# Output projection weights split in other memories and at other times, mixing bias as two float32r products

**Trace summary.** The page is one execution under the profiler, slowest core; times in us unless marked ns, Lnnn a source line. Parts: engine busy times, 40 slices in busy tenths (PEclk is TensorE's granted clock), DMA queues, the critical chain, the costliest instruction groups (busy, mean ns, idle before and its releaser), DMA issues.

```text
span 1593.4 us, 27017 instructions
## 1 busy us (share of the span) xinstructions
PE 1536.8 (96%) x11783; PEld 1251.8 (79%) x11783; DVE 1082.0 (68%) x1055; ACT 840.6 (53%) x806; POOL 118.4 (7%) x168
## 2 busy tenths in 40 slices
PE   6999999999799989999879999999999999999997
PEld 6998999999667779996667777777777777777674
DVE  5685455554535645313269888888988888888997
ACT  4443443333231422214157777777777777777775
POOL 2600000000100021124100000000000000000020
PEclk9999999999899999979879999999999999999999
DMA  8542575546234120014089999999999999999992
GB/s 271 157 141 74 141 235 160 159 117 174 62 116 132 53 55 4 21 22 133 27 301 378 399 383 395 377 376 372 375 376 377 368 378 378 382 372 380 378 388 99
DMA packets 249470, 377.94 MB, mean 237 GB/s; under 512 B 27401, under 2 KB 141305, under 8 KB 249058
## 3 DMA queue, kind: packets, MB, share of 16 engines
q1 hardware_dynamic: 243522, 366.80, 66.0%
q0 software_dynamic: 2032, 6.05, 1.2%
q10 hardware_dynamic: 3792, 3.30, 0.6%
HBM read 368.34 MB, written 7.78 MB: 236 GB/s over the span
## 4 chain that ended last, share of the span: by engine, by line
PE 93%; DVE 5%; ACT 1%; issue 1%; DMA 0%; ACTq 0%; DVEq 0%
PE bank L2314 46%; PE bank L1726 23%; PE bank L1842 6%; PE bank L1989 2%; PE bank L2236 1%; PE bank L1974 1%; PE bank L2245 1%; PE bank L2323 1%; PE bank L1779 1%; PE bank L2185 1%; PE bank L1776 1%; DVE wL L1512 1%; PE bank L2255 0%; PE bank L1865 0%; PE bank L2176 0%
## 5 line engine op out<-in xcount | busy, mean ns | idle before, releaser
L1512 DVE TENSOR_TENSOR wL<-ering,wH 128x2048 fp32r<-128x2048 f32 x264 | 603.6, 2289 | 86.9 <-ACT wH L1013 85.6
L1013 ACT ACTIVATE wH<-ering 128x2048 fp32r<-128x2048 f32 x264 | 505.9, 1917 | 148.2 <-PE bank L2314 148.1
L2314 PE MATMUL bank<-wH,xgH 128*96 128x512 f32 (+1 forms) x768 | 290.5, 378 | 1.4 <-DVE xgL L1519 1.4
L2314 PE MATMUL bank<-wH,xgL 128*96 128x512 f32 (+1 forms) x768 | 287.4, 374 | 0.0
L2314 PE MATMUL bank<-wL,xgH 128*96 128x512 f32 (+1 forms) x768 | 287.3, 374 | 0.0
L2314 PEld LDWEIGHTS bank<-wH,xgH 128*96 128x96 f32 x768 | 124.6, 162 | 44.1 <-DVE xgL L1519 1.7
L2314 PEld LDWEIGHTS bank<-wH,xgL 128*96 128x96 f32 x768 | 124.4, 162 | 44.1
L2314 PEld LDWEIGHTS bank<-wL,xgH 128*96 128x96 f32 x768 | 124.6, 162 | 41.6
L2314 PE MATMUL bank<-wH,hH 128*96 128x512 f32 x352 | 139.5, 396 | 0.3 <-DVE wL L1512 0.3
L2314 PE MATMUL bank<-wH,hL 128*96 128x512 f32 x352 | 138.3, 393 | 0.0
L2314 PE MATMUL bank<-wL,hH 128*96 128x512 f32 x352 | 137.9, 392 | 0.0
(11 more groups left out here) (388 smaller groups left out, 2441.3 us busy)
## 6 DMA issues: line engine op xcount, KB each, us to landing
ering<-m_w_gate SPq DMA_DIRECT2D x88, 1024.0 KB, 7.7
ering<-m_w_up SPq DMA_DIRECT2D x88, 1024.0 KB, 8.2
ering<-m_w_down SPq DMA_DIRECT2D x88, 1024.0 KB, 8.1
arena<-a_w_in SPq DMA_DIRECT2D x16, 1024.0 KB, 5.7
arena<-b_w_rkv SPq DMA_DIRECT2D x12, 1024.0 KB, 5.2
fring<-f_w_gate SPq DMA_DIRECT2D x11, 1024.0 KB, 5.3
fring<-f_w_up SPq DMA_DIRECT2D x11, 1024.0 KB, 5.4
fring<-f_w_down SPq DMA_DIRECT2D x16, 704.0 KB, 4.7
```

Source lines behind the costliest of these rows:

```text
L1013: s_.activation(wH[:, g % HRING, :], ering[:, g % MRING, :], ACT.Copy).then_inc(S["e_hi"], 1)
L1512: v.tensor_tensor(wL[:, g % HRING, :], ering[:, g % MRING, :], wH[:, g % HRING, :].bitcast(F32), ALU.subtract).then_inc(S["e_lo"], 1)
L2314: mm = t.matmul(dst, lhs[l], rhs[r], start=(start and m == 0), stop=(stop and m == 2), skip_group_check=True)
```

**Starting point.**

| what | value |
|---|---|
| median of 3 runs | 1597.78 us |
| profiled execution | 1595.48 us, span 1593.4 us |
| TensorE busy | 1536.8 us (96%) |
| VectorE busy | 1082.0 us (68%) |
| ScalarE busy | 840.6 us (53%) |
| chain that ended last | TensorE 93%, VectorE 5%, ScalarE 1% |
| mixing loop's matmul lines in that chain | L1779 1%, L1776 1% |

**Computes.**

```python
z = jax.nn.gelu(h @ w_in + b_in, approximate=False)     # w_in (1024, 4096)
u, v = jnp.split(z, 2, axis=-1)                         # 2048 each
v = _layernorm(v, ln_g, ln_b)
w_c = jnp.where(mask, w_s[:, :L, :L], 0)                # 8 groups of 128 x 128
mixed = jnp.einsum("gts,bcsgd->bctgd", w_c, vc) + b_s[:, :L].T[:, :, None]
out = u * mixed.reshape(bsz, t, A_WIDTH)
return out @ w_out, v                                   # w_out (2048, 1024)
```

**Patch.** The high part of output piece 0 now goes into the memory that held the token rows (outW1), free when those have been transposed, and is made on ScalarE after the 30th Gelu instead of after the 32nd. Piece 1 takes the memory that needs the whole input projection done. The low parts of pieces 1 and 2 are made at steps 4 and 9 of the mixing loop instead of before and behind it, and the high part of piece 2 at step 4. The bias is split once (ScalarE, ahead of the 29th Gelu, and VectorE, ahead of the first low part), and the float32 bias product becomes two float32r products. A few semaphores are merged to make room for two new ones.

```diff
@@ memories
+            onesR = sba("onesR", [P, P])
+            bsH, bsL = sba("bsH", [P, G, T]), sba("bsL", [P, G, T])
-        outW = [x.rearrange("p (k n) -> p k n", k=AC) for x in (outW0, outW1, outW2)]
+        outW = [x.rearrange("p (k n) -> p k n", k=AC) for x in (outW1, outW0, outW2)]
@@ ScalarE
             def o_w_high(c):
                 act.wait_ge(landed[c % RING], arrival[16 + c])
                 if c == 0:
+                    act.wait_ge(S["tr_ready"], 2 * DC + 2)
+                elif c < 3:
                     act.wait_ge(S["z_ready"], 32)
-                elif c == 1:
-                    act.wait_ge(S["tr_ready"], 2 * DC + 2)
-                elif c >= 3:
+                else:
                     act.wait_ge(S["ao_ready"], c - 2)
                 nc.scalar.activation(outW[c % 3], slot(c % RING, "p (k n) -> p k n", k=AC), ACT.Copy) \
                     .then_inc(S["f_hi"], 1)
 
+            nc.scalar.activation(onesR[:, :], ones[:, :], ACT.Copy)
...
+                if g_ == 28:
+                    act.wait_ge(S["v_norm"], 3)
+                    nc.scalar.activation(bsH[:, :, :], bsB, ACT.Copy).then_inc(S["bias_hi"], 1)
                 nc.scalar.activation(dst, banks[g_ % 4][:, 0:T], ACT.Gelu,
                                      bias=vcol("a_b_in", c)).then_inc(S["gelu_done"], 1)
                 if g_ + 3 < 32:
                     a_w_high(g_ + 3)
+                if g_ == 29:
+                    o_w_high(0)
...
-            o_w_high(0)
             o_w_high(1)
             for c in range(AC):
+                if c == 4:
+                    o_w_high(2)
                 act.wait_ge(S["mix_done"], c + 1)
                 nc.scalar.activation(vH[:, c, :], vP[:, c, :], ACT.Copy).then_inc(S["f_xh"], 1)
-            o_w_high(2)
@@ VectorE
+            dve.wait_ge(S["bias_hi"], 1)
+            v.tensor_tensor(bsL[:, :, :], bsB, bsH[:, :, :].bitcast(F32), ALU.subtract).then_inc(S["bias_lo"], 1)
             o_w_low(0)
-            o_w_low(1)
             dve.wait_ge(S["gelu_done"], 32)
             for c in range(AC + 1):
+                if c in (4, 9):
+                    o_w_low(1 + c // 9)
                 if c < AC:
...
-            o_w_low(2)
@@ TensorE
             pe.wait_ge(S["v_norm"], 3)
-            pe.wait_ge(S["v_rstd"], 3)
+            pe.wait_ge(S["bias_lo"], 1)
...
-                t.matmul(banks[c % 4][:, 0:T], ones[:, :], bsB[:, c // 2, :], start=True, stop=False, skip_group_check=True)
+                t.matmul(banks[c % 4][:, 0:T], onesR[:, :], bsH[:, c // 2, :], start=True, stop=False, skip_group_check=True)
+                t.matmul(banks[c % 4][:, 0:T], onesR[:, :], bsL[:, c // 2, :], start=False, stop=False, skip_group_check=True)
```

More of the change, by code:

```diff
@@ L98, in trunk_kernel @@
             inW01 = [sba(f"inW{i}", [P, 1024]) for i in range(2)]
-            sba("skip_a", [P, 256], F32)
+            onesR = sba("onesR", [P, P])
+            sba("skip_a", [P, 128], F32)
             vH, vL = sba("vH", [P, AC, T]), sba("vL", [P, AC, T])
-            sba("skip_b", [P, 23808], F32)
+            bsH, bsL = sba("bsH", [P, G, T]), sba("bsL", [P, G, T])
+            sba("skip_b", [P, 19200], F32)
             inW2 = sba("inW2", [P, 1024])
@@ L271, in trunk_kernel @@
         S = {}
-        for name in """const pool_order vec_in x_in ws_in wsS_in vec_ready tr_ready xt_ready sq_ready
-            norm_sum rms_ready rinv_ready h_ready f_hi f_lo f_xh f_xl sq_sum gr_ready ws_tr ws_copied ws_masked z_ready gelu_done
+        for name in """const pool_order vec_in x_in wsS_in vec_ready tr_ready xt_ready sq_ready
+            norm_sum rms_ready rinv_ready h_ready f_hi f_lo f_xh f_xl bias_hi bias_lo sq_sum gr_ready ws_tr ws_copied ws_masked z_ready gelu_done
             v_tr v_evac v_aggr std_ready v_rstd v_norm mix_ready mix_done ao_ready ffg_ready ffu_ready
@@ L279, in trunk_kernel @@
             s_done y_part y_ready y_done st_out nat_in q_out gn_mean gn_yc gn_sq gn_var
-            gn_root gn_add g_ready yg_ready wo_ready r_const zero_out outg_in r_logit r_chain r_exp r_e r_sel r_pos r_most xtk_dve
+            gn_root gn_add g_ready yg_ready wo_ready r_const edge_rows r_logit r_chain r_exp r_e r_sel r_pos r_most xtk_dve
             h_tr h_act h_dve e_sx e_ix e_it e_rows e_xtr e_xga e_xgd e_piece e_hi e_lo e_sg e_he e_htr e_hh e_hl e_ya e_yd
@@ L717, in _ @@
             for e in (LAST, E_):
-                pool.dma_start(Dy[CAP * e:CAP * e + 1, :], yS[0:1, :]).then_inc(S["zero_out"], 16)
+                pool.dma_start(Dy[CAP * e:CAP * e + 1, :], yS[0:1, :]).then_inc(S["edge_rows"], 16)
             pool.dma_start(outg[:, :], a["norm_out_g"].rearrange("(o n) -> o n", o=1).to_broadcast([P, D])) \
-                .then_inc(S["outg_in"], 16)
+                .then_inc(S["edge_rows"], 16)
             for c in range(DC):
@@ L724, in _ @@
             norm_add(3, tokens(B[9]))
-            pool.wait_ge(S["zero_out"], 32)
+            pool.wait_ge(S["edge_rows"], 48)
             pool.wait_ge(S["hrow_out"], 48)
@@ L774, in _ @@
                 at += n
-            act.dma_start(wsraw, a["a_w_s"][0].rearrange("g t s -> t g s")).then_inc(S["ws_in"], 16)
+            act.dma_start(wsraw, a["a_w_s"][0].rearrange("g t s -> t g s")).then_inc(S["vec2_in"], 16)
             act.wait_ge(S["const"], 7)
@@ L1657, in _ @@
             assert chain[0] == r_first
-            dve.wait_ge(S["outg_in"], 16)
+            dve.wait_ge(S["edge_rows"], 48)
             with dve.If(dve.value_load(most_i[0:1, 0:1], min_val=0, max_val=T) > CAP):
@@ L1743, in _ @@
                 if n == 0:
-                    pe.wait_ge(S["ws_in"], 16)
+                    pe.wait_ge(S["vec2_in"], 16 * 8)
                     for g_ in range(G):
@@ L1748, in _ @@
                             mm.then_inc(S["ws_tr"], 1)
-                    pe.wait_ge(S["vec2_in"], 16 * 7)
+                    pe.wait_ge(S["vec2_in"], 16 * 8)
                     t.transpose(banks[7][:, 0:VEC_N - P], vecrows[0:VEC_N - P, 1, :], ident[0:VEC_N - P, 0:VEC_N - P]) \
```

**Forecast.** TensorE was taken to bound the kernel before and after, VectorE for a short stretch. Bias 6.5 us, wait 1.7 and clock 1.6 make 9.8 us, so 1597.8 - 9.8 = 1588 us, range 1579 to 1595.

**Effect.** The kernel now needs 0.65% less time.

The changed kernel took 1584.95 us (median of 7, 1581.38 to 1592.01), the kernel before 1597.78 (median of 7, 1589.69 to 1600.77): ratio 0.9935, 95% interval 0.9913 to 0.9956. The forecast was 1588 us, with 1579 to 1595 as its range. The profiled execution took 1584.95 us.

The account below looks back on a forecast made before the run.

Parts of the forecast that it names:

- TensorE waits about 1.7 us: Mixing loop, after four filled banks: TensorE waits until 139.5 us for VectorE's two low parts; removing this gains 1.7 us.
- the clock falls behind that wait: Mixing loop behind the wait: granted clock 0.62 for 4.5 us; it should hold after the change, gaining 1.6 us.
- The 16.8 us that VectorE was to need for its part of the loop: Mixing loop: VectorE's 16 x 0.76 us plus 4.6 for two low parts, equal to TensorE's 16 x 1.05.
- the added work is hidden: Before the loop: bias split, about 2.2 us on ScalarE and 2.6 on VectorE, stands off the path and does no harm.
- The forecast way to slower, a delayed last input block: Input projection's end: bias high part delays it, loop runs at lower clock, about 1605 us; slower by over 1%: 0.04.
- the price of the bias: Mixing loop: two float32r products, 0.27 us together, replace 0.68 per chunk; chunk 1.46 to 1.05 us, gaining 6.5 us.
- the 9.8 us forecast: Mixing loop's whole gain, 26.6 to 16.8 us; later stages start 9.8 us earlier, with nothing taking it back.

**Why the prediction was right, and where its sum was not.**

**The outcome and its main cause.** The kernel became 0.65% faster (ratio 0.9935, interval 0.9913 to 0.9956; 0.9952 with 0.9924 to 0.9981 when measured again). The main cause is the mixing loop of the first layer, which took 19.65 us instead of 26.44, with nearly the same figures in a second pair of profiles. About half of that, 3.3 us, is VectorE's late start with the lower clock behind it: with the output projection's weights in their new memories and at their new times, and the bias still one float32 product, the loop took 23.16 us, without a pause and at a granted clock of 1.00. The other 3.5 us is the split of the bias, whose products went from 0.68 to 0.46 us in a chunk. The totals fit: all executions with the bias left as it was average 1589.5 us (10) and those of the changed kernel 1586.1 (17), 3.3 us apart with a standard error of 1.4, from different sessions.

**Right: where the loop was bound and what would move.** It was said that TensorE waits about 1.7 us while VectorE makes two low parts of the output projection's weights ahead of its first bank, and that the clock falls behind that wait, which costs 1.6 us more. In the trace the wait is 1.65 us, and the two chunks behind it take 4.57 us instead of 2.92. With one low part ahead of the loop and two inside it, where four banks give TensorE room, the wait and the half clock were both gone, and their sum came out as forecast, 3.3 us. The 16.8 us that VectorE was to need for its part of the loop was near too: with a shorter chunk for TensorE (all tiles of 128 rows, which leaves the sample tokens' mixing out) VectorE's steps filled the loop, and it took 16.1 us.

**Right: the added work is hidden.** The bias split takes 2.13 us of ScalarE and 2.55 of VectorE, and the low part behind it was ready over 2 us before TensorE wanted it. The forecast way to slower, a delayed last input block, did not come about. A loop at the lower clock, which that way would have led to, did come about by another way, with the bias split and the weights left at their old memories and times: the pause grows to 2.6 us, since TensorE fills its four banks sooner, and one profiled execution ran the remaining twelve chunks at a granted clock of 0.50, for a loop of 33.7 us. The kernel took 1597.8 us against 1595.98. So here the split of the bias paid only together with the weights' new times.

**Wrong in size: the price of the bias.** The forecast replaced the bias product's 0.68 us by two products at 0.134, the rate inside the projections, and got 1.05 us for a chunk and 6.5 us in all. A chunk took 1.24 us, and the term was worth 3.5. Of the 0.68 us, 0.20 was a surplus paid by whatever follows the position products (the loop's products with the position matrices), and it stayed: behind a projection's block the same float32 product took 0.48, and behind position products the new first product took 0.33 instead of 0.14. 15 x 0.20 = 3.0 us is the gap between the 9.8 us forecast and the 6.8 measured. With the 32-row tile replaced by one of 128 rows, which leaves the sample tokens' mixing out, a chunk took 0.95 us. So 0.29 us of each chunk belongs to that tile: 0.19 in the position products and 0.11 of the surplus in the product behind them. The other 0.09 of the surplus stays open. A hint was in the trace of the kernel before: from start to start its first chunk took 1.36 us (132.08 to 133.44) and the next 1.46 (133.44 to 134.90).

**The total.** 6.8 us in the loop and a start 0.6 us later make 6.15 us at the output projection, and 6.46 in the second pair of profiles. The later start need not be the change's: in the eight profiles the loop starts anywhere from 132.26 to 133.77 us, and with the bias split alone once at 133.65 and once at 132.51. The medians of the first comparison differ by 12.8, those of the second by 6.9. All executions together give 1594.9 us on average before (39 executions, standard error 0.7) and 1586.1 after (17, standard error 0.9), 8.8 us apart; 6.15 is a little over two standard errors from that. At equal mean clock they lie 2.7 to 8.1 us apart, mostly 6 to 8. The first pair of profiles has a further 6.2 us in the recurrent scan of the second layer, in code that the change doesn't touch: TensorE's clock there was 0.50 to 0.61 against 1.00. That long stretch stands in both profiles of the kernel before and in none of the six others, but executions of 1590 to 1592 us, at a lower mean clock, are there in the changed kernel too. Whether the change made them rarer can neither be shown nor excluded with these counts. That the forecast of 1588 lies 3 us from the measured median is partly luck: its loop was 3 us too good, and the clock elsewhere in the executions measured made up for at least as much.

**What to carry to other kernels.**

When a product is replaced, don't price it by its place in a steady row of mixed products: compare it with the same product behind another neighbour, since part of its time can belong to the neighbour. Before an engine is made faster ahead of a wait, look at what follows the wait; a faster TensorE only waited longer here (2.6 us instead of 1.65) and then ran longer at the lower clock, so take the wait away first. And where times differ by less than 1%, compare executions at equal granted clock as well, knowing that this leaves out what the change gains through the clock itself (some 1.6 us here), and trust the stage's own difference over that of two profiles' spans.

**What the runs showed of the hardware that was not expected.**

- Once TensorE's clock had fallen, being busy did not always bring it back: behind a 2.6 us pause it stayed at 0.50 for 26.43 us with TensorE busy for 26.39 of them, in one execution, and came back at about 170 us, in the output projection. In another execution of the same kernel it fell at about 141.6 us and was back at 1.00 at 148.4, inside the loop.
- A chunk at the lower level took 0.54 + 0.24 + 1.42 = 2.20 us against 1.24, so 0.96 of 2.20, 44%, was lost. The Trainium skill, TensorE: Matmul & The Clock Gate, Terms, puts the penalty at the time spent throttled times the share of clock pulses taken away, which is half here; the measured loss is somewhat less.
- The clock fell behind short waits: in the loop, the four profiles with a wait of 1.6 to 2.6 us all had a stretch at the lower level, and the four without one, or with a wait of 1.0 us (the kernel with only 128-row tiles), had none. In the recurrent scan it was low without any wait: 0.59 over 11.50 us in which TensorE was busy throughout.
- A tile with 32 rows of contraction cost 0.29 us more per chunk than one with 128 rows and the same 32 output columns.
